# Routing of an MoE from the unnormalised residual, with a factor per token applied afterwards

## The edit

The kernel no longer makes h2. During the output projection, as each feature tile of x1 comes out, it makes `xs` = x1 times scale2 (without the root mean square), turns it into rows per token, and splits the rows of the first four feature tiles into their halves; the logits are taken from `xs`, six feature tiles ahead and two at the end. The squares are summed by GpSimd, and TensorE closes the sum per token. The factor per token is applied to the logits (with a term from the shift, `lgb`) and, after gathering, to the rows of a group (`hg_scaled`, with the difference of the two shifts, `delta`, for context rows); the shift of the latent tokens is added as the packed rows are copied (`xp_copy`). The mask per expert and the factor ride along in `cx`. Packing goes over three banks in place of two. The counts per expert are made after packing. At the start of the kernel, the slot of `uf` is loaded ahead of the last two `mod` slots, and its products stand between those of the last `mod` slots.

```diff
-SLOTS = [("mod", j) for j in MOD_FIRST]
-SLOTS += [("uf", 0), ("uc", 0), ("mod", 8), ("uc", 1), ("mod", 9), ("mod", 10)]
+SLOTS = [("mod", j) for j in MOD_FIRST[:6]] + [("uf", 0)] + [("mod", j) for j in MOD_FIRST[6:]]
+SLOTS += [("uc", 0), ("mod", 8), ("uc", 1), ("mod", 9), ("mod", 10)]
...
-WINDOW = parts("uf", 0)
+WINDOW = []
...
-            for k in H2_BY_POOL:
-                pool.wait_ge(h2_scaled, k + 1)
-                for a, b, which in SEG:
-                    ins = pool.tensor_scalar(h2T[:, k, a:b], h2T[:, k, a:b], scale2[:, k, which:which + 1],
-                                             modT[:, 24 + k, which:which + 1], ALU.mult, ALU.add)
...
+            for k in range(1, KT - 1):
+                pool.wait_ge(sq_ready, k + 1)
+                if k >= 2:
+                    pool.wait_ge(ssq_step, k - 1)
+                pool.tensor_tensor(sqsum[:], sq[:, 0, :] if k == 1 else sqsum[:], sq[:, k % 2, :], ALU.add).then_inc(ssq_step, 1)
+            pool.wait_ge(chunk_done, PRE_CH)
+            pool.memset(sel_eT[:].rearrange("p a n -> p (a n)").bitcast(F32), 0.0).then_inc(m_done, RING_M)
+            pool.memset(y_hi[:].bitcast(F32), 0.0)
...
+            def ht_high(half, t):
+                act.wait_ge(xs_turned, NT * half + t + 1)
+                act.activation(ht_hi[:, t, 512 * half:512 * half + 512], ps[:, T_BANK[half][t], :], ACT.Copy)\
+                    .then_inc(ht_hi_ready, 1)
+
             for n in range(KT):
                 split_to(WO_CH + n + 4)
                 act.wait_ge(x1_ready, n + 1)
                 square(n, xT[:, n, :])
-            act.wait_ge(ssq_step, KT)
-            act.activation(rstd[:], ps[:, 0, 0:N], ACT.Sqrt, bias=eps_t[:, 0:1], scale=1.0 / D).then_inc(std_ready, 1)
-
-            for k in range(KT):
-                if k in H2_BY_POOL:
-                    continue
-                act.wait_ge(h2_scaled, k + 1)
-                for a, b, which in SEG:
-                    ins = act.activation(h2T[:, k, a:b], h2T[:, k, a:b], ACT.Identity, scale=scale2[:, k, which:which + 1],
-                                         bias=modT[:, 24 + k, which:which + 1])
-                ins.then_inc(h2_ready, 1)
-            act.wait_ge(logits, 1)
-            act.activation(lgT[:], ps[0:GROUPS + NE, 3, 0:N], ACT.Copy).then_inc(logits_out, 1)
-            tok_banks = (0, 4, 6)
+                if n == 4:
+                    for t in range(NT):
+                        ht_high(0, t)
+            act.wait_ge(ssq_step, KT - 1)
+            act.activation(rt[:, 0, 40:43], ps[:, 3, S_COL:S_COL + 2 * NT:2], ACT.Sqrt, bias=eps_t[:, 0:1], scale=1.0 / D)\
+                .then_inc(std_ready, 1)
             for t in range(NT):
-                act.wait_ge(h2_turned, t + 1)
-                act.activation(ht_hi[:, t, :], ps[:, tok_banks[t]:tok_banks[t] + 2, :].rearrange("p a n -> p (a n)"),
-                               ACT.Copy).then_inc(ht_hi_ready, 1)
+                ht_high(1, t)
...
+            def seg_part():
+                act.activation(hg[:], delta[:], ACT.Copy, scale=cmb[:, C_SEG:C_SEG + 1]).then_inc(seg_shift, 1)
+
+            def cmb_copy(nx):
+                act.wait_ge(weighted, nx)
+                act.activation(cmb[:], ps[:, 7, 0:CX], ACT.Copy).then_inc(cmb_ready, 1)
+                act.wait_ge(cmb_ready, nx)
+                seg_part()
+
+            def hg_high(nx):
+                act.wait_ge(hg_full, nx + 1)
+                act.activation(hg_hi[:], hg[:], ACT.Copy).then_inc(hg_hi_ready, 1)
...
+                dve.wait_ge(x1_ready, n + 1)
+                for a, b, which in SEG:
+                    ins = dve.tensor_scalar(xs[:, n, a:b], xT[:, n, a:b], scale2[:, n, which:which + 1], None, ALU.mult)
+                ins.then_inc(xs_ready, 1)
+                if n == 0:
+                    dve.tensor_tensor(dl[:], modT[:, 24:32, 0], modT[:, 24:32, 1], ALU.subtract)
+                    dve.tensor_scalar(rt[:, 0, 48:48 + EPG], iota_s[:, P - EPG:P], -1.0, float(P), ALU.mult, ALU.add)
+                if n == 5:
+                    for t in range(NT):
+                        ht_low(0, t)
+                if n == 6:
+                    dve.wait_ge(logits, 1)
+                    dve.tensor_copy(lg[:].rearrange("p t g -> p (t g)"), ps[:, 0, 0:108]).then_inc(lg_part, 1)
+            split_to(PRE_CH)
+            dve.wait_ge(logits, 2)
+            dve.wait_ge(gr_in, 64)
+            link(dve.tensor_tensor(lgb[:], ps[:, 2, 0:2 * (GROUPS + NE)].rearrange("p (a g) -> p a g", a=2),
+                                   b_gr[:].rearrange("p (a g) -> p a g", a=1).to_broadcast([P, 2, GROUPS + NE]), ALU.add))
+            dve.wait_ge(lg_part, 1)
+            dve.wait_ge(logits, 3)
+            link(dve.tensor_tensor(lg[:].rearrange("p t g -> p (t g)"), lg[:].rearrange("p t g -> p (t g)"), ps[:, 0, 108:216], ALU.add))
             dve.wait_ge(std_ready, 1)
-            link(dve.reciprocal(rstd[:], rstd[:]))
-            for k in range(KT):
-                dve.tensor_tensor(h2T[:, k, :], xT[:, k, :], rstd[:], ALU.mult).then_inc(h2_scaled, 1)
-            split_to(PRE_CH)
-
-            dve.wait_ge(logits_turned, 1)
-            dve.wait_ge(gr_in, 64)
+            link(dve.reciprocal(cx[:, :, C_R:C_R + 1], rt[:, 0, 40:43].rearrange("p (t a) -> p t a", a=1)))
             for t in range(NT):
-                ins = dve.tensor_tensor(lg[:, t, :], ps[:, 2, 36 * t:36 * t + 36], b_gr[:], ALU.add)
+                ins = dve.scalar_tensor_tensor(out=lg[:, t, :], in0=lg[:, t, :], scalar=cx[:, t, C_R:C_R + 1],
+                                               in1=lgb[:, min(t, 1), :], op0=ALU.mult, op1=ALU.add)
...
+            ht_low(1, 0)
             dve.wait_ge(ranks, 1)
-            link(dve.tensor_copy(rk[:], ps[:, 3, 0:12].rearrange("p (t g) -> p t g", t=NT)))
-            link(dve.tensor_copy(tot[:], ps[:, 3, 16:28].rearrange("p (t g) -> p t g", t=NT)))
-            for t in range(1, NT):
-                link(dve.tensor_tensor(rk[:, t, :], rk[:, t, :], tot[:, t - 1, :], ALU.add))
-                link(dve.tensor_tensor(tot[:, t, :], tot[:, t, :], tot[:, t - 1, :], ALU.add))
-            dve.wait_ge(consts_ready, 9)
-            link(dve.tensor_tensor(rk[:], rk[:], goff[:].rearrange("p (a g) -> p a g", a=1).to_broadcast([P, NT, GROUPS]),
-                                   ALU.add))
+            dve.wait_ge(consts_ready, 11)
+            link(dve.tensor_tensor(rk[:], ps[:, 2, 256:268].rearrange("p (t g) -> p t g", t=NT),
+                                   goff[:].rearrange("p (a g) -> p a g", a=1).to_broadcast([P, NT, GROUPS]), ALU.add))
...
+            def hg_scaled(nx, bank=6):
+                dve.wait_ge(gathered, nx + 1)
+                dve.wait_ge(seg_shift, nx + 1)
+                dve.scalar_tensor_tensor(out=hg[:], in0=ps[:, bank:bank + 2, :].rearrange("p a n -> p (a n)"),
+                                         scalar=cmb[:, C_R:C_R + 1], in1=hg[:], op0=ALU.mult, op1=ALU.add).then_inc(hg_full, 1)
+
+            def hg_low(nx):
                 dve.wait_ge(hg_hi_ready, nx + 1)
-                dve.tensor_tensor(hg_lo[:], ps[:, bank:bank + 2, :].rearrange("p a n -> p (a n)"), hg_hi[:].bitcast(F32),
-                                  ALU.subtract).then_inc(hg_ready, 1)
-
-            def mask_e(nx):
-                dve.wait_ge(cmb_ready, nx + 1)
-                dve.tensor_scalar(mask[:], cmb[:], 0.0, None, ALU.is_gt).then_inc(mask_ready, 1)
+                dve.tensor_tensor(hg_lo[:], hg[:], hg_hi[:].bitcast(F32), ALU.subtract).then_inc(hg_ready, 1)
...
+            dve.wait_ge(comb_ready, 1)
             link_item = link
             select_e(0, 3)
+            hg_scaled(0, 5)
+            hg_low(0)
+            for t in range(NT):
+                ins = dve.tensor_tensor(m32[:, t, :, :], og[:, t, :].rearrange("p (g a) -> p g a", a=1).to_broadcast([P, GROUPS, EPG]),
+                                        cx[:, t:t + 1, C_MASK:C_R].to_broadcast([P, GROUPS, EPG]), ALU.mult)
+            ins.then_inc(comb_ready, 1)
...
-            for n in range(1, 8):
+            for n in range(1, 6):
                 mod_slot(n)
                 if n <= 2:
                     xn_turn(5 + n)
                 if n >= 2:
                     mod_turn(n - 1)
+            mod_turn(5)
+            pe.wait_ge(xn_out, KT)
+            pe.wait_ge(x_ready, KT)
+            wait_lo(pe, 0)
+            token_chunk(0, 4, range(2))
+            mod_slot(6)
+            token_chunk(0, 4, range(2, 4)).then_inc(chunk_done, 1)
+            mod_turn(6)
+            mod_slot(7)
+            wait_lo(pe, 1)
+            token_chunk(1, 4, range(1))
             mod_turn(7)
+            token_chunk(1, 4, range(1, 4)).then_inc(chunk_done, 1)
...
+            def turn(k, t):
+
+                half, c = k // 4, P * (k % 4)
+                return pe.transpose(ps[:, T_BANK[half][t], c:c + P], xs[:, k, P * t:P * t + P], ident[:])
+
+            def x1_sums(k):
+
+                if k == KT - 1:
```

(147 more changed lines are left out.)

132 lines of the change are left out of this document (68 added, 64 removed).

## The program it belongs to

```python
def trunk_layer(x, mod, ...):                       # D = 1024; 128 context and 256 latent tokens
    h = rms_norm(x, norm1_g) * (1 + mod[:, 1]) + mod[:, 0]
    u = h @ w_in                                    # q, k, v, uf (Fourier), uc (conv), gates
    ...                                             # attention, Fourier mixing, convolution
    merged = g[:, :, 0] * oa + g[:, :, 1] * of + g[:, :, 2] * oc
    x = x + mod[:, 2] * (merged @ w_out)
    h2 = rms_norm(x, norm2_g) * (1 + mod[:, 4]) + mod[:, 3]
    return x + mod[:, 5] * hier_moe(h2, ...), k, v

def hier_moe(h, ...):                               # 4 groups of 8 experts, hidden 256
    gp = softmax(hf @ w_group + b_group)            # top 1 of the groups
    el = hf @ w_router + b_router                   # top 2 of the 8 experts in that group
    ...
    hid = silu(hf @ w1[e]) * (hf @ w3[e])           # for every expert e
    return sum over e of comb[:, e] * (hid @ w2[e])
```

## Where the time went without the edit

| | before |
|---|---|
| median of 3 runs | 693.65 us |
| profiled execution | 695.11 us, span 693.4 us |
| mean granted TensorE clock | 0.952 of full speed |
| PE busy | 625.4 us (90%) |
| DVE busy | 320.4 us (46%) |
| ACT busy | 211.2 us (30%) |
| HBM read | 161.46 MB, 236 GB/s over the span with what is written |

### Profiler output for the unedited kernel

How to read it: one execution, slowest core, us unless ns; L and a number is a source line. 1 busy time by engine, 2 the same in 40 slices (tenths; PEclk the granted TensorE clock), 3 DMA queues, 4 the chain that set the end, 5 groups by cost and what they waited for, 6 DMA issues and landing times.

```text
span 693.4 us, 9187 instructions
## 1 busy us (share of the span) xinstructions
PE 625.4 (90%) x3479; PEld 427.9 (62%) x3479; DVE 320.4 (46%) x677; ACT 211.2 (30%) x415; POOL 20.6 (3%) x29
## 2 busy tenths in 40 slices
PE   2879999978899999999996779999999999999864
PEld 1668878866899999899993444344343434343323
DVE  1562366975666666366524543323422242133125
ACT  4442333214445455234423221113012211121122
POOL 0000006000000000000004000000000000000000
PEclk9959999999999999999997779999999999999986
DMA  9996769978106505541005968999999999999902
GB/s 300 340 318 213 255 231 306 292 209 230 29 1 169 145 1 148 156 137 46 1 1 186 357 215 294 361 359 366 366 376 357 366 367 378 355 366 367 380 32 91
DMA packets 152542, 164.09 MB, mean 237 GB/s; under 512 B 10404, under 2 KB 140856, under 8 KB 152504
## 3 DMA queue, kind: packets, MB, share of 16 engines
q1 hardware_dynamic: 147560, 161.18, 71.2%
q10 hardware_dynamic: 4944, 2.39, 1.3%
HBM read 161.46 MB, written 2.10 MB: 236 GB/s over the span
## 4 chain that ended last, share of the span: by engine, by line
PE 81%; DVE 6%; DMA 5%; ACT 4%; issue 2%; SPq 1%; POOL 0%; DVEq 0%; ACTq 0%
PE ps L1820 16%; PE ps L1441 12%; PE ps L1442 11%; PE ps L1443 11%; PE ps L1842 8%; PE ps L1478 3%; PE ps L1803 2%; DMA raw<-w_mod 2%; DMA raw_m<-w 1%; PE ps L1793 1%; PE ps L1794 1%; PE ps L1775 1%; PE ps L1804 1%; ACT y_hi L890 1%; DMA x_tok<-x_sample 1%
## 5 line engine op out<-in xcount | busy, mean ns | idle before, releaser
L1441 PE MATMUL ps<-h_hi,w_hi 128*128 128x384 f32 x288 | 101.8, 353 | 5.1 <-ACT sq L803 4.7
L1442 PE MATMUL ps<-h_lo,w_hi 128*128 128x384 f32 x288 | 98.0, 340 | 0.0
L1443 PE MATMUL ps<-h_hi,w_lo 128*128 128x384 f32 x288 | 97.9, 340 | 0.0
L514 DVE TENSOR_TENSOR w_lo<-raw,w_hi 128x1024 fp32r<-128x1024 f32 (+1 forms) x66 | 71.2, 1092 | 39.4 <-ACT w_hi L504 38.6
L1820 PE MATMUL ps<-raw,xp 128*64 128x512 f32 x320 | 74.8, 601 | 0.2
L504 ACT ACTIVATE w_hi<-raw 128x1024 fp32r<-128x1024 f32 (+1 forms) x66 | 61.6, 947 | 27.1 <-DMA raw<-w_in 22.8
L1441 PEld LDWEIGHTS ps<-h_hi,w_hi 128*128 128x128 f32 x288 | 55.2, 192 | 11.5 <-issue 9.5
L1442 PEld LDWEIGHTS ps<-h_lo,w_hi 128*128 128x128 f32 x288 | 55.3, 192 | 0.6 <-issue 0.5
L1443 PEld LDWEIGHTS ps<-h_hi,w_lo 128*128 128x128 f32 x288 | 55.1, 191 | 0.0
L1842 PE MATMUL ps<-raw_o,hdT 128*64 128x512 f32 x96 | 44.8, 611 | 0.0
L1820 PEld LDWEIGHTS ps<-raw,xp 128*64 128x64 f32 x320 | 20.8, 136 | 36.3 <-issue 35.7
(11 more groups left out here) (306 smaller groups left out, 1086.2 us busy)
## 6 DMA issues: line engine op xcount, KB each, us to landing
raw<-w SPq DMA_DIRECT2D x80, 512.0 KB, 8.9
raw<-w_mod SPq DMA_DIRECT2D x24, 1024.0 KB, 9.4
raw_m<-w SPq DMA_DIRECT2D x32, 512.0 KB, 8.6
raw<-w_in SPq DMA_DIRECT2D x28, 512.0 KB, 6.6
raw_o<-w SPq DMA_DIRECT2D x12, 1024.0 KB, 10.9
raw_g<-w SPq DMA_DIRECT2D x8, 1024.0 KB, 9.8
raw<-w SPq DMA_DIRECT2D x8, 1024.0 KB, 10.3
raw<-w_in SPq DMA_DIRECT2D x7, 1024.0 KB, 9.0
```

The lines of the kernel that those rows point to most:

```text
L514: eng.tensor_tensor(cut_chunk(w_lo, kind, i % SPLIT), raw_chunk(kind, s % RING, part), cut_chunk(w_hi, kind, i % SPLIT).bitcast(F32), ALU. ...
L1441: pe.matmul(out, a_hi, b_hi, start=start, stop=False)
L1442: pe.matmul(out, a_hi, b_lo, start=False, stop=False)
L1443: return pe.matmul(out, a_lo, b_hi, start=False, stop=stop)
```

## Measured

The edit saved 0.7% of the run time.

The changed kernel took 688.5 us (median of 10 runs, 684.49 to 692.64) against 693.69 us (692.91 to 696.21) for the kernel before: ratio 0.993, 95% interval 0.9902 to 0.9958. It is faster by 5.2 us, clear of noise, though 0.7% lies within the 2% band that counts as the same; 14 us were forecast, and the time lies above the range.

A forecast was written before the change was run, and what follows sets the result against it. Loading of expert weights was taken to set the rate after the first expert product. 693.65 less 9.5 (hole) less 4.5 (front) gave about 679.5 us, 8 times in 10 between 674.5 and 685.5.

The forecast's parts named there:

- The routing chain: From last projection chunk to first expert product: 15 to 17 us shorter, first expert product near 398 us.
- small matrix products per token: Work the change adds to the routing between projection and first expert product; the prediction gave it no figure.
- The pass over the gathered rows: Routing, gathered rows: one more pass adds 1.1 us; most of the 3.4 us of low halves goes.
- Work moved into the projection: Output projection: the prediction assumed its new products fit into TensorE's slack and gave them no term.
- the front: Start of the kernel: uf products in TensorE's idle time between mod slots let uc start near 53 to 55, about 4.5 us.
- An earlier first expert product: Start of the expert stage: worth only the loading hole, 11 us less about 1.4 us of final_g load, 9.5 us.
- the hole in the loading of expert weights: Expert weights: loading stops near 407 us with twelve slots full, until slots come free near 418 us; 11 us.
- The strongest counter-case: Projection and expert rounds: VectorE waits and longer gather chains cancel the hole's gain, ending near 696 us; held unlikely, slower 0.03.

## Review

### Why the gain was a third of what was forecast

The main cause: small matrix products on TensorE took the place of much of the work that the change removed. From the end of the last projection chunk to the ranks (the places of the tokens in their groups), TensorE ran without a break from 370.2 to 385.7 us, 15.5 us where the kernel before took 20.4, and before the ring of expert weights opened the same kind of product lengthened the projection by 3.71 us. So the first slot of expert weights came free at 412.88 us, 5.0 us earlier than before (417.89), and the span shrank by 6.7 us, the median time by 5.2. With two of those sets of products left out, the time from opening to first free slot fell to 38.45 us (41.83 and 40.81 in two profiles of the changed kernel), and the kernel took 683.68 us, where the changed one beside it took 689.5. That is part of the shortfall and not all of it: 7.1 us of products went, and 3.6 came through up to the ranks, because TensorE then stood waiting for VectorE and ScalarE.

Point by point:

- **The routing chain was to get 15 to 17 us shorter.** This is the step that failed, by the term that the sum put at next to nothing. What was to go did go: the reciprocal (2.56 us), the scalings and the wide logits (6.88 us). But the "small matrix products per token" that it adds got no figure: the removals, 16.9 us if the low halves go whole, less 1.1 for one more pass already give 15.8. The products measured 15.5 us in the changed kernel's chain: 3.71 for the shift's part of the logits, 2.56 for the last logits, 2.5 for the sums of squares, 1.1 for transposes, 3.41 for the difference of the shifts and 2.2 for the ranks. In the kernel before, the same stretch had 11.5 us of TensorE on its chain and 8.9 of everything else. The kernel's order adds to it: the difference of the shifts, which nothing needs before the gathered rows, stands ahead of the ranks on TensorE. The group choice was ready by 381.6 us, and the rank products began at 383.5; the other order was not tried. From opening to first free slot the routing became 5.65 us shorter (47.48 to 41.83), not 16.

- **The pass over the gathered rows.** Behind the ranks the forecast took off most of 3.4 us (the low halves) and added 1.1 for one more pass. The way from the ranks to the first expert product became 0.7 us shorter (24.15 to 23.43). Scaling, high halves and low halves of the gathered rows now follow each other on the chain, 1.29, 1.06 and 1.24 us, where before one pass of 1.12 us stood on it: 2.5 us more, and not 1.1.

- **The size of such a product.** It did not go by its moving columns, those that stream past the side held in the array (the stationary one, which is loaded first). The difference of the shifts has 128 moving columns, the last logits 36 and the sums of squares 2, and all took 0.213 us a pass at a clock of 0.50, two passes a product (2.56 us for 12). All load 128 x 128 floats as the stationary side for every product, at 0.33 us a load there; the kernel before had the 36 weight columns as the stationary side of its logits and 384 tokens moving. The profile of the whole shows the same shift: busy time of weight loads rose by 17.9 us while that of matmuls fell by 2.4. The Trainium skill, "TensorE: Matmul & The Clock Gate", section "LDWEIGHTS (loading the stationary operand)", says that a weight load takes time by the columns of the stationary side; this trace agrees in kind, with 0.19 us for a 128 x 128 load and 0.14 for one of 128 x 64 (expert products), both at full clock. An estimate by the section's formula, columns divided by 1.2, would be 107 and 53 ns; the measurement decides.

- **The clock, which the forecast left out.** The windows of the changed kernel (PE, PEld, DVE, ACT, POOL busy, then the granted clock, DMA share, GB/s):

```profile
360.00:362.00 2.00, 2.00 (x21) 2.00 (x20) 1.29 (x4) 0.52 (x1) 0.59 (x1) 1.00 0.00 0
362.00:364.00 2.00, 2.00 (x18) 2.00 (x18) 0.00 (x0) 0.00 (x0) 0.40 (x1) 0.86 0.00 0
364.00:366.00 2.00, 2.00 (x10) 2.00 (x10) 0.27 (x1) 0.00 (x0) 0.00 (x0) 0.50 0.00 0
...
372.00:376.00 4.00, 4.00 (x29) 4.00 (x28) 0.23 (x1) 0.00 (x0) 1.22 (x2) 0.71 0.89 289
376.00:380.00 4.00, 4.00 (x20) 4.00 (x21) 0.51 (x3) 0.59 (x2) 0.00 (x0) 0.50 1.04 347
```

  TensorE is busy all the time by the profile, and yet its clock fell from 1.00 to 0.50, that is from 2.4 to 1.2 GHz, under the 4.27 us of 36-column logits (from about 363.4 us), gave the next projection chunk 0.32 us for products that took 0.18 at full clock, and fell again under the routing's products. Such a 36-column product took 0.109 us a pass before the fall (3.94 us for 36 in the second profile of the program, at 1.00 until 362 us) and 0.213 after it. With the early logits made twice it sat at 0.50 from 362 to 370 us. The Trainium skill, "TensorE: Matmul & The Clock Gate", section "What's actually happening", ties the clock to how busy the engine has been; here the busy column reads full while the clock falls, so by that rule read on this column the clock would have held, and the measurement decides. With the two sets over the shift left out, TensorE paused for 1.52 us, the clock stayed at 1.00 under the last logits, and their 12 passes took 1.50 us in place of 2.56. For the rest the clock's share is an estimate from the windows: 3.4 us at half clock in the projection would be 1.7 us at full, nearly half of the 3.71 us lost there, and the 10 us at half clock from 373.7 to 383.9 us would be 5. No run holds the clock there, so what it would give back in time is not measured; the kernel before also ran its wide logits at 0.50.

- **Work moved into the projection was taken as free.** The forecast gave it no term. It cost 3.71 us of the way from the first square to the opening of the ring (30.55 to 34.26; 34.27 in a second profile), and this took back what the front had won: the ring opened at 371.05 us, after 370.41 in the kernel before (at 368.95 in the second profile). Making the early logits twice lengthened that stretch to 41.5 us and the kernel to 695.9 us, so there is no slack. With only the front part applied, the stretch was 30.56 us.

- **The front (the new place of the `uf` slot and its products) was to give 4.5 us.** Right in kind and too large. Alone it moved the first square, the opening and the end by 2.9 to 3.0 us in its profile; its median was 691.73 us beside 693.83, ratio 0.9988 with an interval (0.9963 to 1.0013) that holds 1 and allows 2.6 us at most. The figure also rests on a wrong reading. Products with `uc` started at 53.23 us in the changed kernel, where 53 to 55 was forecast, but in the kernel before they had already started at 54.77. The forecast compared with the first Fourier product (59.10 us), behind one whole `uc` chunk that the kernel before had made by then, so a start at 53 to 55 would have been worth under 2 us. In the seven profiles with the new front `uc` starts between 49.58 and 53.23 us; that some come near 4.5 us is luck of the forecast. In the changed kernel's first profile the last tiles of h waited besides: ScalarE issued five loads of tables and cache from 43.73 to 48.3 us before it made their high halves, and TensorE stood still for 3.07 us until 49.53 (1.38 us in the second profile). Moving those issues was not tried.

- **An earlier first expert product was to be worth only the hole in the loading of expert weights, 9.5 us.** Loading stops when the twelve slots are full and starts again with the first free one. The mechanism is right; the size was not reached, as the routing gave 5.65 us and the projection took 3.71 back. Over eight profiles the first free slot lies between 409.3 and 418.0 us, and from it to the end it is always 272 to 275.5 us: 275.5 in the kernel before and with the front alone, 272.2 to 273.8 in the six that have the new routing. The last piece of expert weights is issued 228.2 to 229.8 us behind the first free slot in all eight. Lengthening each expert round by 1.4 us, by putting back the outcome of the round before in single steps, left the time at 688.64 us (the changed kernel: 688.5). What makes the new ones 1.7 to 3.3 us shorter behind the first free slot was not isolated; up to 1.5 us of it lies in the loading, the rest behind its last issue.

- **The strongest counter-case**, that new waits on VectorE inside the projection and longer gather chains in every round hold TensorE and the ring, did not come: a round takes 62.1 us in place of 64.9, and in the projection TensorE did not wait (busy 2.00 of every 2.00 us from 354 to 372 us); its own added products made it longer.

### What to carry to other kernels

Where weights stream into a ring that fills before its first consumer is ready, find the moment at which the first slot comes free and price a change by how far it moves that moment; here the end followed it at 272 to 275.5 us. When work moves from VectorE and ScalarE to TensorE as many small products, count them by weight loads at the clock of that stretch (here 0.43 us a product at half clock and 0.22 at full, whether 2, 36 or 128 columns at half clock), and do not take a stretch in which TensorE is already busy all the time for free. What is needed last may go behind what is needed first in TensorE's order; here that was worth at most 1.9 us and was not tried. When a product starts earlier, compare with the start of the same product in the old trace and not with a later one.

### What the chip showed that was not expected

The granted clock of TensorE fell from 1.00 to 0.50 (2.4 to 1.2 GHz) under back-to-back 36-column products, with the engine busy 2.00 of every 2.00 us. It rose again under a long run of 128-column ones (64 in 9.61 us; 0.50 in 376 to 380 us, 1.00 in 384 to 388), and in the changed kernel under the 4-column products of the ranks (0.50 in 380 to 382 us, 1.00 in 384 to 386). The same program, profiled twice, stood 4.05 us apart at its first Fourier copy (58.51 and 54.46 us), 2.1 us at the first square and 4.7 us at the end; the granted clock in 30 to 60 us was 0.83 in the one and 0.89 in the other.
